# Hybrid layer with grouped experts: the last two expert steps turned, the first expert weights loaded as quarters between mixer units, a ninth weight half held in free rows

### Which function is being tuned?

```python
h = layer_norm(x, ln_in_g, ln_in_b)                      # x: 256 tokens x 2048, float32
mix = hybrid_mixer(h, w_in, ..., w_out)                  # w_in 2048 x 5120, w_out 2048 x 2048
h = layer_norm(DEEPNORM_ALPHA * h + mix, ln1_g, ln1_b)
# router: 32 experts in 8 groups; best group, then the top 2 experts in it, for each token
# each expert, on the tokens that chose it:
hb = jax.nn.silu(xb @ w1[e]) * (xb @ w3[e])              # w1, w3: 2048 x 512
y  = hb @ w2[e]                                          # w2: 512 x 2048
out = layer_norm(DEEPNORM_ALPHA * h + sum_of_gated_y, ln2_g, ln2_b)
```

### Which lines change?

Three things are changed. First, the loads of the first expert halves: seven quarters of 1 MB each (half of a slot) are issued between the loads of the mixer's last units, the others as the ring's rows come free, and half number 8 (the ninth) goes to rows outside the slots, where it is used once in step 0. Second, steps 14 and 15 are interleaved: gate and up of 14, gate and up of 15, down of 14, its combination, down of 15. Third, down of step 15 is loaded and multiplied by output columns (two blocks of 512 columns together, then the third, then the fourth), and its combination uses high and low parts of y where it used plain float32; the adds and statistics of a block of columns follow its combination. The last quarter of the final norm moves from ScalarE and GpSimd to VectorE, and the rows of the last norm are loaded after step 14's down product.

```diff
-    SPLIT_FILLS = range(SLOTS, 20)
+    SPLIT_FILLS = 20
+    EXTRA = SLOTS
...
+        hidden_t_2 = area_c[:].rearrange("p k s -> p (k s)")[:, KT * P:KT * P + CW].rearrange("p (f s) -> p f s", f=FT)
+        one_hot_t_2 = nc.alloc_sbuf_tensor_at("one_hot_t_2", [P, TT, P], F32R, offset=c_at + 4 * (KT * P + CW))
...
+        def slot_of(m):
+            assert m != EXTRA
+            return m if m < EXTRA else (m - 1) % SLOTS
         def arrivals(m):
-            return 16 * sum(2 if i in SPLIT_FILLS else 1 for i in range(m % SLOTS, m + 1, SLOTS))
+            return 16 * sum(2 if i < SPLIT_FILLS else 1
+                            for i in range(m + 1) if i != EXTRA and slot_of(i) == slot_of(m))
+        def quarter_of(m, r):
+            if m == EXTRA:
+                return (flat_d[:, 0:D], area_c[:].rearrange("p k s -> p (k s)")[:, KT * P:KT * P + D])[r]
+            return slots[slot_of(m)][:, r * D:(r + 1) * D]
...
+            ahead = {UNITS * N_IN + 4 + i: at for i, at in enumerate(((2, 0), (2, 1), (7, 1), (0, 0), (0, 1), (1, 0), (1, 1)))}
...
+                if u == UNITS * (N_IN + 2) - 1:
+                    load_norm_rows()
+                    sp.wait_ge(y_b_done, 1)
+                    sp.wait_ge(yc_done, CT)
+                    sp.wait_ge(drained[0], 4)
+                if u in ahead:
+                    load_quarter(*ahead[u])
...
-            load_expert_unit(0, 0, 0)
-            sp.wait_ge(y_b_done, 1)
-            sp.wait_ge(yc_done, CT)
-            load_expert_unit(1, 1, 0)
-            load_expert_unit(2, 2, 0)
-            sp.wait_ge(units_done, N_UNITS - 2)
-            load_expert_unit(3, 3, 0)
-            sp.wait_ge(units_done, N_UNITS)
-            for m in range(4, SLOTS):
-                load_expert_unit(m, m, 0)
...
+            for freed, quarters in ((UNITS - 3, ((3, 0),)), (UNITS - 2, ((3, 1), (6, 0), (6, 1))),
+                                    (UNITS - 1, ((4, 0), (5, 0))), (UNITS, ((4, 1), (5, 1), (7, 0), (EXTRA, 0), (EXTRA, 1)))):
+                sp.wait_ge(units_done, N_UNITS - UNITS + freed)
+                for m, r in quarters:
+                    load_quarter(m, r)
...
+            refills = [((m, m + 1), m - EXTRA - 1) for m in range(EXTRA + 1, EXTRA + SLOTS, 2)]
+            refills += [((EXTRA + SLOTS + 1,), EXTRA + 1), ((EXTRA + SLOTS + 2, EXTRA + SLOTS + 3), EXTRA + 2)]
+            for both, held in refills:
                 for r in range(2):
-                    unit_used((first - SLOTS) // STEP_UNITS, (first - SLOTS) % STEP_UNITS, r)
-                    at = slice(r * D, (r + 1) * D)
-                    for m in range(first, first + 2):
-                        sp.dma_start(slots[m % SLOTS][:, at],
-                                     half_matrix(m % STEP_UNITS, m // STEP_UNITS)[:, at]).then_inc(
-                                         loaded[m % SLOTS], 16)
-            for m in range(SPLIT_FILLS.stop, N_HALVES - 2):
+                    unit_used(0, held, r)
+                    for m in both:
+                        load_quarter(m, r)
...
-            unit_used(PAIRS - 1, STEP_UNITS - 1 - SLOTS)
-            for r in range(2):
-                for m in range(N_HALVES - 2, N_HALVES):
-                    at = slice(r * D, (r + 1) * D)
-                    sp.dma_start(slots[m % SLOTS][:, at], half_matrix(m % STEP_UNITS, PAIRS - 1)[:, at]).then_inc(
-                        loaded[m % SLOTS] if r == 0 else s_tail, 16)
+            for j in range(SLOTS):
+                unit_used(PAIRS - 2, j)
+                load_expert_unit(LAST + j, j, PAIRS - 1)
+            for j in range(SLOTS // 2):
+                last_unit_used(j)
+                load_expert_unit(LAST + SLOTS + j, SLOTS + j, PAIRS - 2)
+            def load_columns(m, at, i, f, first, end, signal):
+                rows_of = w2[0, E - 2 + i].rearrange("(h p r) d -> h p r d", h=2, p=P)[f // 2][:, f % 2]
+                width = (end - first) * CW
+                sp.dma_start(slots[slot_of(m)][:, at * width:(at + 1) * width], rows_of[:, first * CW:end * CW]).then_inc(signal, 16)
+            last_unit_used(SLOTS - 4)
+            for f in range(FT):
+                for i in range(2):
+                    load_columns(N_HALVES - 4 + i, f, i, f, 0, 2, s_wide[f])
+            last_unit_used(SLOTS - 2)
+            for c, signal in ((2, s_third), (3, s_tail)):
+                for f in range(FT):
+                    for i in range(2):
+                        load_columns(N_HALVES - 4 + c, FT * i + f, i, f, c, c + 1, signal[f])
...
-                unit_used(PAIRS - 1, STEP_UNITS - SLOTS)
+                sp.wait_ge(y_ready, NC * (PAIRS - 1))
...
-            def combine_last(c):
-                it = PAIRS - 1
+            def combine_apart(it, c):
                 if c == 0:
-                    pe.wait_ge(gt_drained, it + 1)
+                    pe.wait_ge(gt_drained, PAIRS)
+                    pe.wait_ge(ht_drained, PAIRS)
                 pe.wait_ge(y_drained, NC * it + c + 1)
-                if c >= 2:
-                    pe.wait_ge(comb_added, NC * it + c - 1)
+                pe.wait_ge(comb_added, NC * it + c - 1)
+                turned = one_hot_t_2 if it == PAIRS - 1 else one_hot_t
                 for t in range(TT):
-                    mm = pe.matmul(psum[:, 2 * (c % 2) + t, :], one_hot_t[:, t, :].bitcast(F32), y_sb[:, c, :],
-                                   start=True, stop=True)
+                    bank = 2 * (c % 2) + t
+                    pe.matmul(psum[:, bank, :], turned[:, t, :], y_high[:, c % 2, :], start=True, stop=False)
+                    mm = pe.matmul(psum[:, bank, :], turned[:, t, :], y_low[:, c % 2, :], start=False, stop=True)
                 mm.then_inc(comb_ready, 1)
...
+            def last_two_steps():
+                a, b = PAIRS - 2, PAIRS - 1
+                start = STEP_UNITS * a
+                unit_products(a, a % TWO, lambda j: arrived(start + j), True)
+                gather_ahead(a, a % TWO)
+                turn_hidden(a, a % TWO)
+                pe.wait_ge(ht_drained, a + 1)
+                unit_products(b, b % TWO, lambda j: arrived(start + 2 * UNITS + j), False)
+                pe.wait_ge(comb_added, NC * a)
+                for f in range(FT):
+                    hidden_rows(f, arrived(start + 4 * UNITS + f))
+                    if f == 1:
+                        turn_hidden(b, b % TWO)
+                for c in range(NC):
+                    combine_apart(a, c)
+                wide = [slots[slot_of(STEP_UNITS * PAIRS - 4 + i)].rearrange("p (f c d) -> p f c d", f=FT, c=2) for i in range(2)]
+                narrow = [slots[slot_of(STEP_UNITS * PAIRS - 4 + c)].rearrange("p (i f d) -> p i f d", i=2, f=FT) for c in range(2, NC)]
+                for f in range(FT):
+                    for c in range(2):
+                        if f == 0:
+                            pe.wait_ge(y_drained, NC * b + c - 3)
+                        last_rows(f, c, [wide[i][:, f, c, :] for i in range(2)], s_wide)
+                for f in range(FT):
+                    if f == FT - 1:
+                        combine_apart(b, 0)
+                    last_rows(f, 2, [narrow[0][:, i, f, :] for i in range(2)], s_third)
+                combine_apart(b, 1)
+                for f in range(FT):
+                    last_rows(f, 3, [narrow[1][:, i, f, :] for i in range(2)], s_tail)
+                combine_apart(b, 2)
+                combine_apart(b, 3)
...
+            for it in range(PAIRS - 2):
+                step(it, it == 0)
+            last_two_steps()
...
-            def keep_y_last(c):
-                act.wait_ge(y_ready, NC * (PAIRS - 1) + c + 1)
-                act.activation(y_sb[:, c, :], psum[:, 4 + c, :], ACT.Copy).then_inc(y_drained, 1)
...
+            def last_step():
+                it = PAIRS - 1
+                keep_slot_gates(it)
+                keep_gathered(it, (2, 3))
+                act.wait_ge(experts_done, (STEP_UNITS - 1) * (it - 1) + 3 * UNITS)
+                act.activation(silu_h, psum[:, 0, :], ACT.Silu).then_inc(silu_ready, 1)
+                keep_turned(it, hidden_t_2, one_hot_t_2)
+                for c in range(NC):
+                    keep_y_high(it - 1, c)
+                for c in range(NC):
+                    keep_y_high(it, c, True)
...
-            act.wait_ge(scale_ready, TT * 3)
-            act.activation(area_b[:, TT - 1, D // 2:], area_a[:, TT - 1, D // 2:], ACT.Identity,
-                           scale=rstd[:, TT - 1, 2:3], bias=rstd[:, TT - 1, 3:4]).then_inc(normed, 1)
...
+            def add_last(c):
+                dve.wait_ge(comb_ready, NC * (PAIRS - 1) + c + 1)
+                cols = slice(c * CW, (c + 1) * CW)
+                for t in range(TT):
+                    v.tensor_tensor(area_a[:, t, cols], area_a[:, t, cols], psum[:, 2 * (c % 2) + t, :],
+                                    ALU.add).then_inc(comb_added if t == TT - 1 else first_added, 1)
```

(187 more changed lines are left out.)

51 lines of the change are left out of this document (27 added, 24 removed).

### What does the profiler show before the change?

The page is one execution under the profiler, slowest core; times in us unless marked ns, Lnnn a source line. Parts: engine busy times, 40 slices in busy tenths (PEclk is TensorE's granted clock), DMA queues, the critical chain, the costliest instruction groups (busy, mean ns, idle before and its releaser), DMA issues.

```text
span 1329.8 us, 15699 instructions
## 1 busy us (share of the span) xinstructions
PE 1250.0 (94%) x6894; PEld 720.7 (54%) x6894; DVE 435.4 (33%) x620; ACT 314.2 (24%) x526; POOL 16.9 (1%) x20
## 2 busy tenths in 40 slices
PE   3999999999999999999999999999999998999992
PEld 3989999988754444444444443444444443444331
DVE  5878886764441102111020111102021111102016
ACT  4444333444331121111211111111211111121101
POOL 2000000000000000000000000000000000000001
PEclk9999999999989999999999999999999999999997
DMA  7465555555999999999999999999999999999991
GB/s 272 158 210 178 176 190 161 185 191 175 351 419 421 416 425 427 429 427 427 428 428 427 428 427 427 428 426 429 427 427 429 426 428 427 427 427 429 427 380 65
DMA packets 64649, 472.30 MB, mean 355 GB/s; under 512 B 7250, under 2 KB 7826, under 8 KB 37442
## 3 DMA queue, kind: packets, MB, share of 16 engines
q1 hardware_dynamic: 61296, 469.83, 86.6%
q10 hardware_dynamic: 3282, 1.43, 0.4%
HBM read 469.14 MB, written 2.10 MB: 354 GB/s over the span
## 4 chain that ended last, share of the span: by engine, by line
PE 72%; DMA 22%; DVE 3%; issue 1%; ACT 1%; SPq 0%; ACTq 0%; DVEq 0%
PE psum L718 29%; PE psum L485 16%; DMA ring<-in_w_dram 13%; DMA area_g<-in_w_dram 9%; PE psum L512 8%; PE psum L757 7%; PE psum L654 6%; PE psum L681 2%; PE psum L682 2%; DMA area_a<-in_x_dram 1%; PE psum L703 1%; DVE area_b L1554 0%; DVE area_b L1550 0%; DVE area_d L1116 0%; ACT area_d L1025 0%
## 5 line engine op out<-in xcount | busy, mean ns | idle before, releaser
L718 PE MATMUL psum<-ring,area_c 128*64 128x512 f32 x1536 | 349.9, 604 | 14.1 <-DMA ring<-in_w_dram 14.1
L718 PEld LDWEIGHTS psum<-ring,area_c 128*64 128x64 f32 x1536 | 108.3, 138 | 220.1 <-issue 218.2
L1477 DVE TENSOR_TENSOR area_a<-area_a,psum 128x512 f32<-128x512 f32 x64 | 43.9, 686 | 429.0 <-PE psum L682 411.7
L757 PE MATMUL psum<-ring,area_d 128*64 128x512 f32 x768 | 168.3, 593 | 4.3 <-ACT area_d L1025 3.7
L485 PE MATMUL psum<-in_high,w_high 128*128 128x256 f32 x576 | 164.9, 286 | 3.0 <-DVE in_low L1109 3.0
L989 ACT ACTIVATE area_c<-psum,gain 128x128 f32<-128x128 f32 x256 | 96.5, 461 | 296.0 <-PE psum L654 296.0
L485 PE MATMUL psum<-in_low,w_high 128*128 128x256 f32 x576 | 164.2, 285 | 0.0
L485 PE MATMUL psum<-in_high,w_low 128*128 128x256 f32 x576 | 164.2, 285 | 0.0
L1124 DVE TENSOR_TENSOR w_low<-ring,w_high 128x2048 fp32r<-128x2048 f32 x56 | 128.3, 2290 | 80.9 <-ACT w_high L836 80.8
L836 ACT ACTIVATE w_high<-ring 128x2048 fp32r<-128x2048 f32 x56 | 107.1, 1915 | 165.3 <-PE psum L485 93.6
L718 PE MATMUL psum<-slot,area_c 128*64 128x512 f32 x256 | 116.4, 603 | 10.2 <-DMA area_g<-in_w_dram 10.2
(11 more groups left out here) (179 smaller groups left out, 989.2 us busy)
## 6 DMA issues: line engine op xcount, KB each, us to landing
ring<-in_w_dram SPq DMA_DIRECT2D x134, 2048.0 KB, 26.2
slot<-in_w_dram SPq DMA_DIRECT2D x22, 2048.0 KB, 24.1
area_g<-in_w_dram SPq DMA_DIRECT2D x22, 2048.0 KB, 28.6
ring<-in_w_in_dram SPq DMA_DIRECT2D x40, 1024.0 KB, 5.0
ring<-in_w_dram SPq DMA_DIRECT2D x20, 1024.0 KB, 10.3
ring<-in_w_out_dram SPq DMA_DIRECT2D x16, 1024.0 KB, 5.1
slot<-in_w_dram SPq DMA_DIRECT2D x4, 1024.0 KB, 8.1
area_g<-in_w_dram SPq DMA_DIRECT2D x4, 1024.0 KB, 10.2
```

The lines of the kernel that those rows point to most:

```text
L718: mm = pe.matmul(psum[i * CAP:(i + 1) * CAP, j // UNITS, :], gathered[:, kk, i * CAP:(i + 1) * CAP], w[i][:, r, :], start=kk == 0, stop=kk ...
L757: mm = pe.matmul(psum[i * CAP:(i + 1) * CAP, 4 + c, :], hidden_t[:, f, i * CAP:(i + 1) * CAP], w[i][:, f % 2, c, :], start=f == 0, stop=f ...
L1477: v.tensor_tensor(area_a[:, 0, cols], area_a[:, 0, cols], psum[:, at, :], ALU.add)
```

### How fast was the old version?

| | |
|---|---|
| median of three runs | 1334.23 us |
| profiled execution, its own time | 1331.56 us |
| span of its profile | 1329.8 us |
| TensorE (PE) busy | 1250.0 us, 94% |
| VectorE (DVE) busy | 435.4 us, 33% |
| ScalarE (ACT) busy | 314.2 us, 24% |
| moved by DMA | 472.30 MB, mean 355 GB/s |
| PE share of the chain that ended last | 72% |
| DMA share of that chain | 22% |

### What was expected?

The DMA queue and PE were taken to bound the expert stage together, the last weights' landing setting the end. Net 7 us at the start, 9 at the end and 2 to 4 in the norm gave about 20: 1313 us, range 1304 to 1322.

### What happened to the run time?

About level: a run takes 0.36% less time than it did.

The changed kernel took 1325.83 us, the median of six runs from 1325.4 to 1327.76 us, against 1330.47 us for the kernel before in the same comparison (six runs, 1329.45 to 1334.44). The ratio is 0.9964, with a 95% interval from 0.9951 to 0.9977: about 4.6 us faster where some 20 us were forecast. The forecast was counted from 1334.23 us, the first median of the kernel before; counted from 1330.47 us its 1313 us would be 17.5 us. In a second comparison it was 1325.25 against 1330.19 us, ratio 0.9953 (0.9936 to 0.9971). The profiled span went from 1329.8 to 1324.1 us.

The account below looks back on a forecast made before the run.

Parts of the forecast that it names:

- the head start of the loads: Start of the experts: nearly 19 MB of weights landed instead of about 13, about 10 us, net 7 us after narrower rows.
- the turned last steps with the loads by columns: End of the expert stage, steps 14 and 15: less work behind the last product, net 9 us faster.
- 4 us for full slots: Start of the experts: some 4 us in which all slots are full, subtracted from the early loads' gain.
- 12 us behind the last product less 5 that stay: End of step 15: last statistics end 12 us behind the last down products before, about 5 us after.
- the serial combination: Step 14: copy, low part, product and add per block in a chain, PE waiting on it, some 5 us more.
- the hidden turn of step 15: Step 15's turn, counted as hidden within the net 9 us at the end; no separate size given.
- 3 us for the narrower rows: Last down weights: loaded in narrower rows at the mixer's 320 GB/s, costing about 3 us.
- 2 to 4 us in the final norm: Final norm: L1550's 3.29 us form returns to about 1.2 us without GpSimd beside it; net 2 to 4 us.
- The strongest way to slower: Mixer, slots and tail together: about 1341 us; slower by over 0.3% was given 0.04.
- the quarters hold up the mixer: Mixer's last units: seven quarter loads delay the mixer's own loads by 2.45 us each, 17 us.
- the full slots eat the head start: Start of the experts: full slots use up the early loads' gain, one part of the about 1341 us case.

### Why was the prediction wrong?

The forecast was 1313 us, about 20 us faster; the measured gain is 4.6 us (1330.47 to 1325.83 us, ratio 0.9964, interval 0.9951 to 0.9977). The direction was right, the size not. Two terms of the sum failed, by about the same amount: the head start of the loads, put at 7 us net, was worth nothing, and the turned last steps with the loads by columns, put at 9 us, brought at most 2. The early loads alone took 1332.08 us against 1331.3 (ratio 1.0001), and without them the changed kernel kept all of its gain (1326.06 against 1331.3 us). Most of what was gained is the last quarter of the final norm, which alone gave 3.2 us.

1. *The head start of about 10 us, given back from 24.3 us of waits for loads.* This step failed: the waits did not shrink (24.8 us in all before, 24.3 with the early loads alone, 26.5 in the changed kernel). The lead was there, 7.4 MB or 17 us of the queue at 320 us. But a lead can't be larger than the slots: weights can only be ahead of TensorE by what the slots hold. In both kernels the engine that issues the loads stood some 17 us until TensorE freed the first slots (16.9 and 17.8 us). In the kernel before, loads were still landing all that time, at 434 GB/s from 377 to 379 us; in the changed one everything had landed and the queue moved 0 GB/s. By 475 us both kernels had loaded the same. The error was to compare the loaded bytes at the start of the experts (19 MB against 13) and carry the difference to the end, less only 4 us for full slots. The kernel before needed nothing more there: from 500 to 700 us its TensorE is busy for 198.12 of 200 us, and it waits for no load between 372 and 700 us. The waits that I counted on begin after 700 us, when the slots that had been full have been used up, and then the rate of 428 GB/s sets them, with TensorE a little faster. No earlier start reaches them. That the start does count on the other side of the limit was shown by holding the first loads back to 360 us: 7.7 MB less by 500 us, and 18.1 us more at the end. As for the rate, the Trainium skill (DMA: Bandwidth & Descriptors, Specifications) gives a fabric ceiling of 435 GB/s; the 428 GB/s of these windows at a share of 1.01 lie just under it, so the trace agrees.

2. *The turned steps and loads by columns, net 9 us.* This step failed too. Its premise was that the end is set by when the last weights land. In the kernel before TensorE's last wait for weights ended at 1243.7 us, 55 us ahead of its last product, so the end was already TensorE's (start us, us, what):

```profile
1243.73 8.69 PE psum L718 x32
...
1275.47 7.04 PE psum L718 x32
...
1285.17 13.95 PE psum L757 x64
```

The 9 us do not follow from the prediction's own terms either: 12 us behind the last product less 5 that stay, less 5 for the serial combination, plus the hidden turn of step 15, which took 2.7 us (1282.51 to 1285.17), make 4.7. Measured, the part behind the last product came out nearly as forecast, 12.1 us before and 6.1 after. What was missed is that the last product itself moved from 1299.12 to 1303.42 us. The two traces account for nearly all of these 4.3 us: the combinations of step 15's first two blocks now lie ahead of the last product (2.3 us), waits for loads are 1.7 us longer, step 14's serial combination takes 6.1 us where the same products took 4.5 between the units (1.6 us; I had charged 5), the experts began 1.2 us later in this execution, and the hidden turn gives 2.7 back. The last statistics end only 1.65 us earlier, which is within the spread of executions, and 1.3 us come from the branch on the overflow flag, which moved ahead of the last adds and which I had not counted.

Nor could the loads by columns shorten this end. When the changed kernel's last wait for weights ends, at 1273.6 us, TensorE has 29.7 us of work left (7.1 of products, 6.1 of step 14's combination with VectorE in the loop, 14.2 of step 15's products, the rest its combinations). The queue moved 8.7 MB from there to 1299 us, about 2.1 of them rows of the last norm; some 6.6 MB of weights take some 19 us at the 343 GB/s of that stretch, and TensorE waited for none of them. With half of the last products left out, 7 us of work, and every load kept, the kernel took 1318.8 us beside 1325.25: 6.5 us less. How much the turned steps bring without the earlier branch was not tried.

3. *3 us for the narrower rows.* The rate did fall, to 335 to 374 GB/s at a share of 0.97 to 0.98 between 1280 and 1295 us, but off the path, so it cost nothing that can be seen. The 3 us would also be those of two of the four halves: 4.2 MB take 3.3 us longer at 320 than at 428 GB/s, all four halves 6.6.

4. *2 to 4 us in the final norm.* The size was right, 3.2 us measured with this change alone, but the way to it only in part. The one operation that the prediction named, 3.29 us back to 1.2, gives 2.1 us, and the two operations that VectorE takes over cost 2.5, so by these alone nothing would be left. A second operation was as slow, and with both the norm became 1.4 us shorter; another 1.4 us came from the store, where only one piece of 512 KB and not two was issued behind the norm's last operation. In the kernel before, VectorE's operations of 1.28 us took 3.24 and 3.36 us while GpSimd's ran beside them. The Trainium skill (SBUF — State Buffer, SBUF: two separate sides) says that VectorE, in an operation with two inputs in SBUF, and GpSimd, in one that reads SBUF, take one shared pair of ports as an exclusive lock, one blocked while the other holds it. The trace agrees: an operation of VectorE that started at 1317.56 us ended near 1320.8, 1.1 us after the GpSimd one that had begun at 1316.49 and taken 3.23 us. The one of VectorE that had begun at 1316.24 us, ahead of GpSimd's, kept its 1.28 us.

The strongest way to slower had three parts. That the quarters hold up the mixer did not come about: in the traces TensorE is busy for all of 275 to 350 us in both kernels. That the full slots eat the head start did, and the turned steps did hide little of the tail.

### What carries over to other kernels?

A head start for a stream of loads is worth something only if the buffers would not fill up without it. Look in the kernel before at the time between the start and the consumer's first wait for data: if the issuing engine waits there for a free buffer and the consumer waits for nothing, an earlier start ends at that buffer. Before splitting the last load finely, add up the consumer's work behind its last wait for data and compare it with the time that the rest of the data needs: here it was 29.7 us against some 19, and by this reckoning only less work for TensorE behind that wait, or an earlier end of the wait, could have helped. Do it for the kernel before too: there the last wait lay 55 us ahead of the last product. Add up a term from its parts: the 9 us for the end were 4.7 by the parts named. Give an idle engine no share of a final elementwise pass until the same operation has been seen beside it: here sharing cost 3.2 us.

### What did the runs show of the hardware?

A wait of TensorE for a load can cost more than its length. In the kernel before it stood for 2.7 us until 1243.73 us; from 1244 to 1247 us the granted clock was 0.50, the lower level of 1.2 GHz, and the 32 products behind the wait took 8.69 us where the same 32 took 7.04 at 1.00:

```profile
1245.00:1246.00 1.00, 1.00 (x4) 0.27 (x2) 0.00 (x0) 0.00 (x0) 0.00 (x0) 0.50 1.12 475
```

The same is seen behind the pause of 2.7 us for step 15's turned rows, but not in every execution: the 64 down products took 13.95 us in the kernel before, and 15.65 with 0.50 granted between 1287 and 1289 us in the run with the early loads alone.

The store at the very end took 3.0 us behind the last operation of the norm when VectorE alone had worked there, and 4.4 us with GpSimd's part, in the profiled executions: one piece of 512 KB against two. A second stream of loads did not disturb TensorE: with the DMA share at 0.97 in place of 0.58 between 275 and 320 us its busy time stayed at 45.00 of 45 us, with 205 and 204 products in the record.
